# Forming the sample tokens' new recurrent states in the feed-forward part instead of the mixer

### Which function is being tuned?

```python
# one token: h_new = exp(dt*a) * h + (dt*x) outer B ;  y = C . h_new + D*x
def step(h, inp):
    cs, cd = inp
    return cd[..., None, None] * h + cs, h
...
x = x + jnp.concatenate([y_ssd, y_pool], axis=-1) @ w_out
hn = rmsnorm(x, norm2_w)
u = hn @ w_up
u, ffn_new = causal_dwconv(u, ffn_buf, ffn_conv_w, ffn_conv_b)
gate, val = jnp.split(u, 2, axis=-1)
x = x + (jax.nn.silu(gate) * val) @ w_down
return x, h_new.astype(x.dtype), conv_new, pool_new, ffn_new
```

### What does the change do?

The mixer keeps only the product with C and its sum; its second product, the update and the store are gone, and a piece's buffer is free once GpSimd has read it. The 48 updates are done in the feed-forward part, 16 a tile in tiles 0 to 2, behind row blocks 0, 1 and 2 (5, 5 and 6): the pieces are loaded a second time, into four buffers, the loads of a piece two steps ahead of its use (the first four ahead of tile 0's row blocks). dt*x, decay and B stay in SBUF for it.

```diff
     h_ld = [signal(f"h_ld{i}", 16) for i in range(2)]
-    h_st = [signal(f"h_st{i}", 16) for i in range(2)]
+    h_st = [signal(f"h_st{i}", 16) for i in range(4)]
+    g_ld = [signal(f"g_ld{i}", 16) for i in range(4)]
+    g_pool = signal("g_pool")
+    g_dve = signal("g_dve")
     h_pool = signal("h_pool")
...
     Hs = [Hs4[:, i, :].rearrange("p (a n) -> p a n", a=4) for i in range(2)]
-    Tb = Hs4[:, 2, :].rearrange("p (a n) -> p a n", a=4)
     Pb = Hs4[:, 3, :].rearrange("p (a n) -> p a n", a=4)
-    dtx_r = sb(ws, "dtx_r", [128, 3, P])
     y_r = sb(ws, "y_r", [128, 3, P])
-    dec_r = sb(ws, "dec_r", [128, 3])
-    B_r = sb(ws, "B_r", [128, NST])
     C_r = sb(ws, "C_r", [128, NST])
...
                 e.tensor_reduce(y_r[:, s, rows], Pb, AX.X, ALU.add).then_inc(*h_dve.did(i, "y"))
-                wait(e, h_pool, i, "xb")
-                e.scalar_tensor_tensor(Hs[i % 2], Hs[i % 2], dec_r[:, s:s + 1], Tb,
-                                       ALU.mult, ALU.add).then_inc(*h_dve.did(i, "h"))
...
                 e.tensor_tensor(Pb, Hs[i % 2], bc(C_r[:].unsqueeze(1), [128, PC, NST]), ALU.mult).then_inc(*h_pool.did(i, "hc"))
-                wait(e, h_dve, i - 1, "h")
-                e.tensor_tensor(Tb, bc(dtx_r[:, s, rows].unsqueeze(2), [128, PC, NST]), bc(B_r[:].unsqueeze(1), [128, PC, NST]),
-                                ALU.mult).then_inc(*h_pool.did(i, "xb"))
...
             if i >= 2:
-                e.wait_ge(*h_st[i % 2].after(i - 2))
+                e.wait_ge(*h_pool.after(i - 2, "hc"))
             e.dma_start(out=Hs4[:, i % 2, :], in_=ssm_in[:, s, rows.start * NST:rows.stop * NST]).then_inc(*h_ld[i % 2].did(i))
-        def state_store(e, i):
-            s, rows = step_rows(i)
-            e.wait_ge(*h_dve.after(i, "h"))
-            e.dma_start(out=ssm_out[:, s, rows.start * NST:rows.stop * NST], in_=Hs4[:, i % 2, :]).then_inc(*h_st[i % 2].did(i))
-
         def sample_back(e, src, i, what):
-            e.wait_ge(*h_st[i].after(NIT - 2 + i))
+            e.wait_ge(*h_pool.after(NIT - 2 + i, "hc"))
             if what == "z":
...
                         rows_out(e, c - 2)
-                    state_store(e, i)
                     state_load(e, i + 2)
...
     xb = sb(fst, "xb", [128, 2, D])
+    Hf = sb(fst, "Hf", [128, 4, PC * NST])
+    Tf = sb(fst, "Tf", [128, 2, PC * NST])
     xr = WA[:, up_at:up_at + 4 * D].bitcast(F32).rearrange("p (a b) -> p a b", a=2)
...
+    def updates(t, j):
+
+        first = 16 * t + (0, 5, 10, 16)[j]
+        return range(first, first + (5, 5, 6, 0)[j]) if t < LAST else range(0)
+
+    def rows4(v):
+        return v.rearrange("p (a n) -> p a n", a=PC)
+
     def dn_bank(j):
...
             e.activation(sq, sq, AF.Exp, scale=-0.5).then_inc(*dn_act.did(t, j, "rstd"))
+
+        def update_load(e, i):
+            s, rows = step_rows(i)
+            if i >= 4:
+                e.wait_ge(*h_st[i % 4].after(i - 4))
+            e.dma_start(out=Hf[:, i % 4, :], in_=ssm_in[:, s, rows.start * NST:rows.stop * NST]).then_inc(*g_ld[i % 4].did(i))
+
+        def update_store(e, i):
+            s, rows = step_rows(i)
+            e.wait_ge(*g_dve.after(i))
+            e.dma_start(out=ssm_out[:, s, rows.start * NST:rows.stop * NST], in_=Hf[:, i % 4, :]).then_inc(*h_st[i % 4].did(i))
+
+        def update_rows(e, t, j):
+            for i in updates(t, j):
+                update_store(e, i)
+                if 2 <= i < NIT - 2:
+                    update_load(e, i + 2)
+
+        def update_term(e, i):
+            s, rows = step_rows(i)
+            if i >= 2:
+                e.wait_ge(*g_dve.after(i - 2))
+            e.tensor_tensor(rows4(Tf[:, i % 2, :]), bc(dtx_r[:, s, rows].unsqueeze(2), [128, PC, NST]),
+                            bc(B_r[:].unsqueeze(1), [128, PC, NST]), ALU.mult).then_inc(*g_pool.did(i))
+
+        def update_state(e, i):
+            s, _ = step_rows(i)
+            e.wait_ge(*g_ld[i % 4].after(i))
+            e.wait_ge(*g_pool.after(i))
+            e.scalar_tensor_tensor(Hf[:, i % 4, :], Hf[:, i % 4, :], dec_r[:, s:s + 1], Tf[:, i % 2, :],
+                                   ALU.mult, ALU.add).then_inc(*g_dve.did(i))
...
                 load_residual(e, t, 1)
+                if t == 0:
+                    for i in range(4):
+                        update_load(e, i)
                 for j in range(4):
                     if t < LAST and j + 2 < len(norm_blocks(t + 1)):
                         load_rows(e, t + 1, j + 2)
+                    update_rows(e, t, j)
                     if t == LAST and j == 3:
...
             e.wait_ge(*old_st.total())
-            for i in range(2):
+            for i in range(4):
                 e.wait_ge(*h_st[i].total())
...
                         e.tensor_copy(halo2[:, cc, :], Rt(half, fc)[:, T2:T2 + 2]).then_inc(*up_pool.did(t, fc, half, "save"))
+                for j in range(4):
+                    for i in updates(t, j):
+                        update_term(e, i)
...
                             final_rows(e, t, j - 1)
+                        for i in updates(t, j):
+                            update_state(e, i)
                     final_rows(e, t, 3)
```

More of the change, by code:

```diff
@@ L134, in build_pass @@
     eps_t = sb(st, "eps_t", [128, 1])
+    dtx_r = sb(st, "dtx_r", [128, 3, P])
+    dec_r = sb(st, "dec_r", [128, 3])
+    B_r = sb(st, "B_r", [128, NST])
     n1w = vecA[:, 0:8]
```

### What did one profiled run look like?

The page is one execution under the profiler, slowest core; times in us unless marked ns, Lnnn a source line. Parts: engine busy times, 40 slices in busy tenths (PEclk is TensorE's granted clock), DMA queues, the critical chain, the costliest instruction groups (busy, mean ns, idle before and its releaser), DMA issues. The chain is left out here.

```text
span 1220.9 us, 30531 instructions; the slowest of 8 cores (1215.1 to 1220.9 us)
## 1 busy us (share of the span) xinstructions
PE 1074.2 (88%) x8161; PEld 646.3 (53%) x8243; DVE 887.7 (73%) x1719; ACT 844.6 (69%) x1865; POOL 414.2 (34%) x907
## 2 busy tenths in 40 slices
PE   2378779888899888989887889999999999989997
PEld 1365566666666666666665434444444444445554
DVE  1356788888888888888886439936993699348873
ACT  4078778777877878778786258846884688457742
POOL 4221533344334434433243048502640264013310
PEclk9779999999999999999999899999999999989999
DMA  9780292212212122122169859614001400220003
GB/s 184 111 120 9 51 171 85 83 54 96 71 53 80 68 82 71 58 78 73 61 126 179 159 141 160 112 69 140 1 1 70 138 1 2 69 96 37 2 13 122
DMA packets 55691, 100.68 MB, mean 82 GB/s; under 512 B 8065, under 2 KB 35641, under 8 KB 55412
## 3 DMA queue, kind: packets, MB, share of 16 engines
q0 software_dynamic: 20640, 30.07, 17.3%
q1 hardware_dynamic: 34022, 65.12, 16.2%
q10 hardware_dynamic: 862, 3.54, 1.0%
HBM read 104.09 MB, written 25.76 MB: 106 GB/s over the span
## 5 line engine op out<-in xcount | busy, mean ns | idle before, releaser
L2568 PE MATMUL ps<-hnA,WA 128*128 128x512 bf16 x1408 | 310.4, 381 | 6.3 <-DVE hnA L2308 3.9
L2301 DVE SCALAR_TENSOR_TENSOR A<-R,vecB,A 128x512 f32<-128x512 f32 x352 | 243.5, 747 | 34.4 <-ACT A L2465 27.9
L2568 PEld LDWEIGHTS ps<-hnA,WA 128*128 128x128 bf16 x1408 | 136.4, 98 | 169.5 <-issue 10.5
L1503 DVE SCALAR_TENSOR_TENSOR Acc<-Rst,vecA,Acc 128x256 f32<-128x256 f32 x384 | 172.2, 512 | 43.2 <-ACT Acc L1069 32.3
L497 PE MATMUL ps<-hnA,WA 128*128 128x256 bf16 x1280 | 172.0, 282 | 12.8 <-ACT Acc L1069 12.8
L2448 POOL COPY halo<-R 128x2 f32<-128x2 f32 x176 | 83.6, 475 | 283.2 <-ACT R L2464 277.8
L2360 PE MATMUL ps<-w_dn_sb,actT 128*128 128x512 bf16 x688 | 152.2, 379 | 2.4 <-DVE actT L2292 1.5
L497 PEld LDWEIGHTS ps<-hnA,WA 128*128 128x128 bf16 x1280 | 124.5, 101 | 40.6 <-issue 18.2
L2464 ACT ACTIVATE R<-ps 128x512 f32<-128x512 f32 x176 | 105.3, 598 | 54.0 <-PE ps L2568 40.9
L2465 ACT ACTIVATE A<-ps,vecB 128x512 f32<-128x512 f32 x176 | 136.2, 774 | 0.0
L1879 POOL COPY Rst<-halo 128x3 f32<-128x3 f32 x128 | 31.9, 251 | 278.3 <-DVE Acc L1503 261.9
(11 more groups left out here) (270 smaller groups left out, 1914.9 us busy)
## 6 DMA issues: line engine op xcount, KB each, us to landing
WA<-w_up POOLq DMA_DIRECT2D x10, 1024.0 KB, 23.3
xres<-x_p SPq DMA_DIRECT2D x16, 512.0 KB, 4.9
x2s<-xres SPq DMA_DIRECT2D x16, 512.0 KB, 2.8
WA<-x2s SPq DMA_DIRECT2D x16, 512.0 KB, 4.2
y_p<-WA SPq DMA_DIRECT2D x16, 512.0 KB, 3.2
xin<-x_p SPq DMA_DIRECT2D x13, 512.0 KB, 4.0
Hs<-st_ssm SPq DMA_DIRECT2D x48, 128.0 KB, 2.1
ssm_s<-Hs SPq DMA_DIRECT2D x48, 128.0 KB, 1.8
```

Source lines behind the costliest of these rows:

```text
L1503: e.scalar_tensor_tensor(Acc[n % 6], Rst[n % 4][:, k:k + T1], cw(k, CONV_ORDER[n % 16]), Acc[n % 6], ALU.mult, ALU.add).then_inc(*conv_dve ...
L2301: e.scalar_tensor_tensor(At(half, fc), Rt(half, fc)[:, k:k + T2], fw(k, cc), At(half, fc), ALU.mult, ALU.add).then_inc(*up_dve.did(t, fc, ...
L2568: m = e.matmul(ps[:, 2 * half + fc % 2, :].rearrange("p (a b) -> p a b", a=2), w_up_of(kc, cc), hnA[:, :, kc, :], start=kc == 0, stop=kc == 7)
```

### What were the times without the change?

| | before |
|---|---|
| device time, median of 3 | 1225.64 us (1225.29 to 1229.19) |
| profiled execution, its own time | 1222.45 us |
| span of its slowest core | 1220.9 us (cores 1215.1 to 1220.9) |
| TensorE busy | 1074.2 us, 88% |
| VectorE busy | 887.7 us, 73% |
| ScalarE busy | 844.6 us, 69% |
| GpSimd busy | 414.2 us, 34% |
| DMA | 100.68 MB, mean 82 GB/s |

### What did the forecast say?

TensorE and VectorE were taken to share the mixer's bound, TensorE to bound the feed-forward part. Sum: 1225.6 - 14 (mixer) + 33 (handovers) + 3 (clock) = 1248 us, range 1226 to 1268.

### Did it help?

Run time went up by 2.3%.

| | before | after |
|---|---|---|
| device time, median | 1225.47 us (4 runs) | 1255.88 us (4 runs, 1248.97 to 1256.08) |
| ratio to before, 95% interval | 1 | 1.0231 [1.0188, 1.0273] |
| profiled execution, its own time | 1222.45 us | 1248.97 us |
| span of its slowest core | 1220.9 us (core 6) | 1247.4 us (core 7) |
| TensorE busy | 1074.2 us, 88% | 1086.2 us, 87% |

The kernel is slower by 2.3%. The profiled execution is the fastest of the four; in the other three the slowest core took 1254.2 to 1254.5 us while the median core stayed at 1244. So the page accounts for 26.5 us, and the further 7 us of the slowest core in those runs are in no trace.

What follows compares the result with a forecast made beforehand.

Steps and rivals of the forecast that it cites:

- The mixer gives back 14 us of the 32.5 us taken off VectorE: Mixer: 48 updates of 677 ns leave VectorE, but TensorE keeps all its work, so only 14 us come back.
- By busy time the updates fit behind a row block: Feed-forward part: five updates take 3.4 us of VectorE's time, within a row block of about 10.4 us.
- Late loads make each handover 8 to 14 us longer, 11 as the likeliest: Three handovers between feed-forward tiles: updates wait for state loads, delaying residual, scaling and up projection; 33 us lost in all.
- the two reasons given for the late loads: Feed-forward part: four buffers leave only two updates per block loaded; SyncE issues other loads after y stores and row loads.
- A clock that falls in the pauses adds 3 us: Handovers between feed-forward tiles: a clock that falls in the longer pauses may add 3 us.
- The way to the other side: VectorE sets mixer pace, nearly 32.5 us return; handover pauses 8 us each, 24 in all; about 1217 us; faster: chance 0.12.

### Why was the prediction right in the main, and where it was off?

The main cause of the measured outcome: the 48 state updates, whose work fits into VectorE's gaps during the down projection, wait there for state loads, and VectorE, working in order, carries that wait into the residual and the scaling that release the next up projection. TensorE paused 13.8 to 16.8 us ahead of the up projections of tiles 1 and 2, where it had paused 1.3 to 3.6 us. Without the updates' stores and all but four of their loads, but with all their work in place, the kernel took 0.989 of the time before; with them 1.023. The difference, 3.4% or about 42 us, is the price of the loads and stores.

**The mixer gives back 14 us of the 32.5 us taken off VectorE.** The forecast took this much since TensorE and VectorE share the bound in the mixer. Right, a little low: 17.5 us on the page (699.5 against 717.0 us to the first up projection), and 15 us when the updates were left out of the feed-forward part altogether (ratio 0.9878 [0.9841, 0.9914]). The size was a choice without a sum. The shared bound fits the windows: from 200 to 600 us TensorE's busy time rose from 356.6 to 377.8 us and VectorE's fell from 343.6 to 332.1. (The 50 us that the forecast read, with VectorE at 44.2 us, was the one of five neighbours in which VectorE was busiest; the others had 41.4 to 42.9.) With GpSimd's product put back in the mixer the time was the same (0.9856), so it isn't GpSimd's relief. That it is VectorE's rather than the missing state store's is argued, not shown.

**By busy time the updates fit behind a row block.** Right: with their work alone in place the pauses were 1.3 to 3.6 us. They took 545 ns each on average instead of the 677 ns assumed. One reading was off: without late loads block 1's updates were said to end at 818 us, where the forecast's own figures, final rows from 815.63 for 1.28 us and then 3.4 us of updates, give 820.

**Late loads make each handover 8 to 14 us longer, 11 as the likeliest.** The mechanism was right, and this is the term that was mis-sized: the three handovers grew by 15.9, 14.1 and 10.3 us, 40.3 in all against 33. The order of events was placed well: two updates of a block found their piece, the rest waited, the block's first load left SyncE behind the y store and the row loads. The landing was too short. 2.1 us, or somewhat later behind the 512 KB loads, was the guess; it took 7.0 us from issue at 804.71 to the update at 811.73. So block 1's updates ended at 816.3 us, where the forecast, moved by the mixer's 17.5 us, had 809.5 to 813.5. Of the 15.9 us of the first handover 10.1 were there when block 2's residual began; block 2 added the rest.

**Of the two reasons given for the late loads, SyncE's order and the four buffers, neither is enough.** With the updates' stores and loads on ScalarE's queue, which has no y rows, the ratio went from 1.0231 to 1.0151: about 10 us. (By the median core of the profiled executions, 1243.2 against 1236.9, it is 6 us.) ScalarE has row work and waits of its own, so this isn't the whole price of the order; in block 2 the first store left ScalarE 1.3 us after the second of two updates was done. With two more buffers and loads four pieces ahead besides it went to 1.0020: 16 us more. Another 16 us are between that and the work alone at 0.9890, where a state load of a block and the residual's load land late: in the first handover the residual's load made 3.0 of 4.7 us. How the two share the other handovers stays open. With the loads alone moved, to GpSimd, and the stores left in SyncE's order nothing was gained (1.0237): a buffer comes free with its store, and one store seen landed at 814.7 us, 6.9 us after SyncE began the block's stores at 807.8, held the last update of the block until 818.9.

State loads on ScalarE's queue still came behind SyncE's row loads: one issued at 805.56 landed 5.8 us later. The Trainium skill says in "DMA: Bandwidth & Descriptors", under "Issuing engines are not separate DMA queues", that DMAs started by different engines run on the same 16 DMA engines and interleave. By that a second queue frees a transfer from another engine's waits and order, not from traffic, and the trace agrees with its 5.8 us.

**A clock that falls in the pauses adds 3 us.** Right: up projections 1 and 2 took 2.0 and 1.7 us more, 3.7 us in all, and the granted clock over the 7.5 us behind a pause of 16.27 us was 0.68, where it was 1.00 before.

**The way to the other side, about 1217 us, with the mixer's gain near 32.5 us and short pauses.** It needed nearly all of 32.5 us in the mixer and pauses of 8 us. The mixer gave half of that, and the pauses of tiles 1 and 2 were 13.8 us or more.

The sum was -14 + 33 + 3 = +22 us, against -17.5 + 40.3 + 3.7 = +26.5 us on the page (up projection 0 and the end cancel). The mixer gave 3.5 us more than forecast and the handovers took 7.3 us more; the two errors pull opposite ways, so a part of the closeness is luck. By the medians the kernel lost 30.4 us, 4 us more than on the page, by a slowest core that is in no trace.

### What carries over to other kernels?

Work moved to where its engine is idle must bring its data with it: before placing a load-compute-store ring behind another engine's work, count how many steps of one gap find their data loaded, and for each further step a load landing at the traffic of that place (up to 7.0 us here, not 2.1), with the landing of the store that frees its buffer where that comes last. If the engine also makes what the bottleneck waits for, every such wait goes to the bottleneck in full. And look at the whole stream that issues the transfers: a ring's load can go out no earlier than the store that frees its buffer, so moving the loads alone out of a blocked queue gained nothing here (1.0237 against 1.0231; the stores alone were not tried). A queue of another engine has that engine's waits in it.

### What did the runs show of the hardware?

- A 128 KB load had a median of 2.1 us from issue to landing in the mixer before, and of 3.2 us there after. Issued next to or behind 512 KB loads, single ones took 4.7, 5.8 and 7.0 us.
- Behind the pause of 16.27 us TensorE's granted clock was 0.68 over 7.5 us and 1.00 over the next 8 us, and the up projection took 2.0 us more:

```profile
842.00:850.00 8.00, 8.00 (x39) 3.64 (x38) 5.95 (x9) 7.05 (x12) 2.48 (x9) 1.00 0.62 231
```

- The same update (128 x 256 f32, both inputs in SBUF) had a median of 482 ns in the mixer and 484 ns in the feed-forward part, but means of 677 and 545 ns, with single ones up to 1372 and 884 ns. The Trainium skill, "SBUF — State Buffer", section "SBUF: two separate sides", says that a VectorE operation with two SBUF inputs and a GpSimd operation that reads SBUF lock each other out for whole instructions. By that the long ones are those that met a GpSimd operation. The trace after agrees: the nine updates that began while a GpSimd product ran took 710 to 884 ns, and the 29 with no GpSimd instruction beside them 474 to 485 ns. One of the nine:

```profile
812.36 0.61 POOL L2306 TENSOR_TENSOR Tf<-dtx_r,B_r 128x256 f32<-128x256 f32 x1 [10.44 <-DVE Hf L2313]
812.37 0.88 DVE L2313 SCALAR_TENSOR_TENSOR Hf<-Hf,dec_r,Tf 128x256 f32<-128x256 f32 x1 [0.15 <-DMA Hf<-st_ssm]
```
